# Gate and up projections with tokens stationary, and their product transposed on TensorE

**Trace summary.** One profiled execution on the slowest core, in us unless ns is written; L12 is line 12 of the kernel. 1 busy time (PEld: TensorE's weight loads), 2 busy tenths in 40 slices (PEclk: granted clock), 3 DMA queues, 4 the chain that ended last, 5 costly groups with the idle time before them and its releaser, 6 DMA issues.

```text
span 3632.3 us, 53591 instructions
## 1 busy us (share of the span) xinstructions
PE 3480.5 (96%) x23288; PEld 3204.6 (88%) x23288; DVE 1943.6 (54%) x2476; ACT 1605.3 (44%) x2205; POOL 71.6 (2%) x70
## 2 busy tenths in 40 slices
PE   8999999999899998889999999989999899999998
PEld 8989888878889888679998899879988799989996
DVE  4664554665555647664444444554467544444444
ACT  4564444454543524453444344343455543344443
POOL 0000000000001010000000000000000000000000
PEclk9999999999999999999999999999999999999999
DMA  6455444454442423344555555544433355555554
GB/s 236 157 200 186 151 164 167 161 174 168 147 153 93 151 68 119 128 151 174 185 180 190 186 180 183 184 168 173 167 105 116 140 186 181 179 195 181 182 174 149
DMA packets 83210, 593.31 MB, mean 163 GB/s; under 512 B 9184, under 2 KB 9568, under 8 KB 12192
## 3 DMA queue, kind: packets, MB, share of 16 engines
q1 hardware_dynamic: 80688, 576.23, 45.2%
q0 software_dynamic: 2288, 13.67, 1.0%
HBM read 587.76 MB, written 2.10 MB: 162 GB/s over the span
## 4 chain that ended last, share of the span: by engine, by line
PE 83%; issue 9%; DVE 5%; ACT 2%; POOL 0%; DMA 0%; DVEq 0%; ACTq 0%; POOLq 0%
PE ps L2059 83%; DVE wlo L1248 1%; ACT whi L560 1%; ACT sq L570 0%; DVE l L1394 0%; PE ps L2628 0%; POOL st L449 0%; DVE l L1383 0%; DVE l L1379 0%; DVE l L1378 0%; DVE l L1837 0%; DVE l L1382 0%; DMA xres<-in_x 0%; DVE l L1882 0%; DVE xres L1333 0%
## 5 line engine op out<-in xcount | busy, mean ns | idle before, releaser
L1248 DVE TENSOR_TENSOR wlo<-raw,whi 128x1024 fp32r<-128x1024 f32 x1091 | 1313.8, 1223 | 1271.4 <-ACT whi L560 1269.9
L560 ACT ACTIVATE whi<-raw 128x1024 fp32r<-128x1024 f32 x1091 | 1124.1, 1054 | 948.7 <-PE ps L2059 874.9
L2059 PE MATMUL ps<-xhi,whi 128*128 128x256 f32 (+1 forms) x4976 | 1419.0, 285 | 0.0
L2059 PE MATMUL ps<-xhi,wlo 128*128 128x256 f32 (+1 forms) x4976 | 1409.7, 283 | 0.0
L2059 PE MATMUL ps<-xlo,whi 128*128 128x256 f32 (+1 forms) x4976 | 1409.7, 283 | 0.0
L2059 PEld LDWEIGHTS ps<-xhi,whi 128*128 128x128 f32 (+1 forms) x4976 | 952.5, 191 | 3.2 <-issue 0.7
L2059 PEld LDWEIGHTS ps<-xlo,whi 128*128 128x128 f32 (+1 forms) x4976 | 952.4, 191 | 2.1 <-issue 0.7
L2059 PEld LDWEIGHTS ps<-xhi,wlo 128*128 128x128 f32 (+1 forms) x4976 | 952.0, 191 | 0.7
L2059 PE MATMUL ps<-whi,xhi 128*128 128x512 f32 x1184 | 477.7, 403 | 16.2 <-DVE xlo L1295 7.8
L2059 PE MATMUL ps<-whi,xlo 128*128 128x512 f32 x1184 | 465.0, 393 | 0.0
L2059 PE MATMUL ps<-wlo,xhi 128*128 128x512 f32 x1184 | 464.7, 392 | 0.0
(11 more groups left out here) (320 smaller groups left out, 1832.8 us busy)
## 6 DMA issues: line engine op xcount, KB each, us to landing
raw<-in_ffn_gu SPq DMA_DIRECT2D x176, 1024.0 KB, 5.0
raw<-in_ffn_down SPq DMA_DIRECT2D x88, 1024.0 KB, 5.0
raw<-in_ev_in SPq DMA_DIRECT2D x64, 1024.0 KB, 5.0
raw<-in_ab_in SPq DMA_DIRECT2D x64, 1024.0 KB, 4.9
raw<-in_od_in SPq DMA_DIRECT2D x48, 1024.0 KB, 4.9
raw<-in_nsa_in SPq DMA_DIRECT2D x40, 1024.0 KB, 5.0
raw<-in_ev_out SPq DMA_DIRECT2D x16, 1024.0 KB, 4.9
raw<-in_od_out SPq DMA_DIRECT2D x16, 1024.0 KB, 5.0
```

What stands on the lines that cost most here:

```text
L560: self.e.activation(m.hi[i % NSPLIT][:, 0:w], m.raw[t % NRAW][:, off:off + w], ACT.Copy).then_inc(*self.up("hi", i))
L1248: self.e.tensor_tensor(m.lo[i % NSPLIT][:, 0:w], m.raw[t % NRAW][:, off:off + w], m.hi[i % NSPLIT][:, 0:w].bitcast(F32), SUB).then_inc(*se ...
L2059: return self.e.matmul(out, l, r, start=start, stop=stop, skip_group_check=True)
```

**Old kernel.**

- time, median of 3 runs (lowest, highest): 3634.02 us (3632.85, 3634.28)
- the profiled execution: its time, its span: 3634.16 us, 3632.3 us
- TensorE busy, weight loads busy: 96%, 88% of the span
- VectorE, ScalarE busy: 54%, 44%
- the 16 DMA engines busy, on q1: 45.2%
- chain that ended last, by engine: TensorE 83%, issue 9%, VectorE 5%, ScalarE 2%
- mean granted TensorE clock: 0.984
- silu of one bank (x44), median: 594 ns
- multiply of one bank (x44), median: 684 ns
- copy to `fhh` (x44), subtraction to `fhl` (x44), medians: 632 ns, 692 ns

**Reference program.**

```python
def _swiglu(u, w_gu, w_down):
    gate, up = jnp.split(u @ w_gu, 2, axis=-1)
    return (jax.nn.silu(gate) * up) @ w_down
```

**Modification.** Gate and up go to mode A, so their results have tokens on partitions. Silu and the multiply work on one token half (128 tokens by 512 features) at a time. A new background job transposes the product on TensorE, four 128 x 128 blocks for each token half, into a PSUM bank; ScalarE rounds this bank to `f_hh` and VectorE subtracts for `f_hl`, where before both read the product in SBUF.

```diff
+    def turned(self, tag, i, nb, half):                                  # ScalarE
+        m = self.m
+        yield
+        for tt in range(2):
+            self.wait_ge("f_T", tag, nb, tt)
+            if half:
+                self.wait_ge("acc", "down" + tag, 0, 3)
+            b = self.bank("f_T", tag, nb, tt)
+            self.e.activation(m.f_hh[:, 4 * i:4 * i + 4, tt * 128:(tt + 1) * 128], b.t.rearrange("p (c n) -> p c n", c=4),
+                              ACT.Copy).then_inc(*self.up("f_hi", tag, nb, tt))
+            yield
...
-                for q in range(2):
-                    b = self.bank("acc", "gate" + tag, nb, q)
-                    s = (2 * nb + q) % 4
+                for tt in range(2):
+                    b = self.bank("acc", "gate" + tag, nb, tt)
                     if nb >= 2:
-                        self.wait_ge("f_lo", tag, nb - 2, q)
-                    e.activation(m.f_t[s], b.t, ACT.Silu).then_inc(*self.up("f_silu", tag, nb, q, frees=[b]))
+                        self.wait_ge("f_T", tag, nb - 2, tt)
+                    e.activation(m.f_t[(2 * nb + tt) % 4], b.t, ACT.Silu).then_inc(
+                        *self.up("f_silu", tag, nb, tt, frees=[b]))
                 self.proj(4)
-                for q in range(2):
-                    k = i * 4 + q * 2
-                    s3 = halves(m.f_t[(2 * nb + q) % 4])
-                    self.wait_ge("f_h", tag, nb, q)
-                    if half:
-                        self.wait_ge("acc", "down" + tag, 0, 3)
-                    e.activation(m.f_hh[:, k:k + 2, :], s3, ACT.Copy).then_inc(*self.up("f_hi", tag, nb, q))
+                self.bg(self.turned(tag, i, nb, half))
...
+    def turned(self, tag, i, nb):                                        # VectorE
+        m = self.m
+        yield
+        for tt in range(2):
+            hs = m.f_hh[:, 4 * i:4 * i + 4, tt * 128:(tt + 1) * 128]
+            b = self.bank("f_T", tag, nb, tt)
+            self.wait_ge("f_hi", tag, nb, tt)
+            self.e.tensor_tensor(m.f_hl[:, 4 * i:4 * i + 4, tt * 128:(tt + 1) * 128],
+                                 b.t.rearrange("p (c n) -> p c n", c=4), hs.bitcast(F32), SUB).then_inc(
+                *self.up("f_lo", tag, nb, tt, frees=[b]))
+            yield
...
-                for q in range(2):
-                    k = i * 4 + q * 2
-                    s = m.f_t[(2 * nb + q) % 4]
-                    b = self.bank("acc", "up" + tag, nb, q)
-                    self.wait_ge("acc", "up" + tag, nb)
-                    self.wait_ge("f_silu", tag, nb, q)
-                    e.tensor_tensor(s, s, b.t, MUL).then_inc(*self.up("f_h", tag, nb, q, frees=[b]))
-                    self.wait_ge("f_hi", tag, nb, q)
-                    e.tensor_tensor(m.f_hl[:, k:k + 2, :], halves(s), m.f_hh[:, k:k + 2, :].bitcast(F32), SUB).then_inc(
-                        *self.up("f_lo", tag, nb, q))
+                self.wait_ge("acc", "up" + tag, nb)
+                for tt in range(2):
+                    s = m.f_t[(2 * nb + tt) % 4]
+                    b = self.bank("acc", "up" + tag, nb, tt)
+                    self.wait_ge("f_silu", tag, nb, tt)
+                    e.tensor_tensor(s, s, b.t, MUL).then_inc(*self.up("f_h", tag, nb, tt, frees=[b]))
+                self.bg(self.turned(tag, i, nb))
...
+    def turned(self, tag, nb):                                           # TensorE
+        m = self.m
+        yield
+        for tt in range(2):
+            b = self.take("ps", "f_T", tag, nb, tt)
+            self.wait_ge("f_h", tag, nb, tt)
+            for i in range(4):
+                t = self.e.transpose(b.t[:, i * 128:(i + 1) * 128],
+                                     m.f_t[(2 * nb + tt) % 4][:, i * 128:(i + 1) * 128], m.ident)
+            t.then_inc(*self.up("f_T", tag, nb, tt))
+            yield
...
-                self.project(("gate" + tag, nb), f"ffn_gu{layer}", range(nb * 4, nb * 4 + 4), "B", x)
-                self.project(("up" + tag, nb), f"ffn_gu{layer}", range((11 + nb) * 4, (11 + nb) * 4 + 4), "B", x)
-            h = lambda k: ("f_lo", tag, blocks[0] + k // 4, k % 4 // 2)
+                self.project(("gate" + tag, nb), f"ffn_gu{layer}", range(nb * 4, nb * 4 + 4), "A", x)
+                self.project(("up" + tag, nb), f"ffn_gu{layer}", range((11 + nb) * 4, (11 + nb) * 4 + 4), "A", x)
+                self.bg(self.turned(tag, nb))
+            h = lambda k: ("f_lo", tag, blocks[0] + k // 4, 1)
```

**Forecast.** The prediction took TensorE to bound the kernel where the change acts, its matmuls starting without a gap. From 3634 us it took 56 us for fewer starts and added 23 us for transposes: 3601 us, range 3590 to 3622 us.

**After the run.** The edit saved 0.94% of the run time.

| | before | after |
|---|---|---|
| time, median of 4 runs (lowest, highest) | 3633.43 us (3632.69, 3634.28) | 3599.08 us (3598.45, 3599.76) |
| ratio of the times, 95% interval | | 0.9906 (0.9894, 0.9917) |
| the profiled execution: its time, its span | 3634.16 us, 3632.3 us | 3598.45 us, 3596.6 us |
| mean granted TensorE clock | 0.984 | 0.985 |

The kernel is 34 us, 0.9%, faster. From the page of the kernel after: busy time by engine, the chain that ended last, and TensorE's groups of matmuls (busy us, mean ns of one, idle before).

A forecast was written before the change was run, and what follows sets the result against it.

The forecast's parts named there:

- the switch between matmuls: Gate and up on TensorE: the same columns stream, but the switch comes half as often; 0.0133 us saved for each of 4224.
- The gain: Gate and up: 0.2267 us for each 512-column matmul against 0.2400 us for two of 256; 4224 x 0.0133 = 56 us.
- The transposes: Added on TensorE in gate and up: 44 groups of four, about 0.52 us each with the return, 23 us in all.
- The product in time: Transposes come two weight pieces (5.4 us) into the next projection; the two multiplies take 0.7 us each, so no wait.
- The doubt: Gate and up might run at the down projection's 0.2333 us: gain 28 us, net 5 us, kernel 3629 us.
- The path to a slower kernel: Gate and up at the slower pace, each transpose group costing 1.04 us: 3634 - 28 + 46 = 3652 us; chance of slower 0.05.

**Why the prediction was right.**

The forecast was 3601 us, range 3590 to 3622; the kernel takes 3599.08 us, against 3633.43 us before.

**The main cause.** The kernel is 34 us faster because gate and up start half as many matmuls, worth 56.2 us, and the added transposes take back only 20.3 us. TensorE's list is the path in the feed-forward layers: in the last one it is busy for the whole 753.5 us before and 735.5 us after, at the full clock. The change halves the number of matmuls in gate and up, and of the weight loads that go with them one for one, with the same columns streamed: one start of 512 columns takes 0.2267 us, two of 256 take 0.2400 us. With each 512-column matmul cut into two of 256, tokens still stationary, the kernel took 3652.7 us, 53.6 us more, and the pace was 0.1200 us a matmul again: the number of starts is the cause, not the swap of operands. Whether a start's 0.013 us is owed to the matmul or to its weight load is not shown. The forecast spoke of the switch between matmuls; but the weight loads too were on record without a gap before (210.91 of 211.00 us in gate and up), and the cut doubled both.

**The gain, said to be 56 us** (4224 matmuls at 0.2267 us in place of pairs at 0.1200 us). With the transposes left out, and no other step of the program shifted, the two layers were 28.1 us shorter each than before, 56.2 us together. The step that carried it, taking the pace from the first layer's projections because they have the same stationary tiles (xhi and xlo, the high and low part of the activations) and the same stream of weights, held: 33 starts in 7.48 us, 0.2267 us each.

**The transposes, said to cost 23 us** (44 groups of 0.52 us). Leaving them out saved 20.6 us (3578.5 us against 3599.1 us). A group costs 0.47 us in the timeline, a little less than said: the guess had put four transposes at 0.44 us and the return at 0.08 us, and they took 0.36 us and 0.11 us.

**The product in time.** It was said that the multiplies would be done before TensorE comes to the transposes, two weight pieces (5.4 us) into the next projection. The profile shows no idle time of TensorE before any of the 176. In a block of the first layer that the change touches, the two multiplies ran from 1721.6 to 1722.9 us and the first transpose started at 1726.9 us. The first block of that layer did both groups at once, one piece in, and there too the product was ready (multiplies from 1677.2 to 1678.5 us, transposes from 1679.7 us).

**The doubt, the slower pace of the down projection (0.2333 us).** The forecast named it but could not say why it would not hold for gate and up. It goes with the stationary tile: with xhi and xlo as its stationary operand in place of the product's tiles, the down projection ran at 443 matmuls in 100 us instead of 430, and the kernel took 3585.0 us. A further run showed how near the doubt was: with xhi and xlo placed elsewhere in the partition, and the same instructions, gate and up ran slower by 0.0064 us a matmul and the changed kernel took 3629.2 us, only 4 us less than the kernel before. The kernel before was not run with the tiles moved, so what the change would bring there is not measured.

**The path to a slower kernel (3652 us)** needed both the slower pace and a group at 1.04 us. Neither came: the pace was 0.2267 us, the group 0.47 us.

The sum of the measured parts is 56.2 - 20.3 = 35.9 us by the windows. The fourth layer, untouched, was 1.6 us longer and the short stretches around the layers 1.4 us shorter, so the span of the profiled executions fell by 35.7 us; the medians of the times differ by 34.4 us.

**What to carry to other kernels.**

Where TensorE is the path and its list has no gaps, count starts as well as columns: two matmuls of 256 columns (0.2400 us) cost more than one of 512 (0.2267 us), and a transposition on the same engine has to be paid from that difference. Take the pace from rows with the same stationary tile in the same place, not only of the same shape. When a part is cut out for an experiment, look at the stages that the edit does not touch too: here a dropped job put 13.1 us into another layer, and the whole time alone would have said that the transposes cost 7.4 us.

**What the runs showed of the hardware.**

Start to start, at a granted clock of 1.00 (the level of 2.4 GHz), a float32r matmul (the type of the rounded high and low parts) takes 0.2267 us for 512 columns with xhi or xlo stationary, and 0.1200 us for 256, whether the activations or the weights are stationary. If the columns' part is proportional, two times 0.1200 less 0.2267 leaves 0.0133 us a start, and the run with cut matmuls gave 0.0130 us. A start is a matmul with its weight load; no run here has the one without the other. The split is an estimate for these two lengths only: the float32 transposes, of 128 columns each, took 0.36 us for four, 0.09 us each, where it would give 0.067 us. The Trainium skill, "TensorE: Matmul & The Clock Gate", section "Wait — 56ns, not 53.3ns?", gives a fixed cost of about 2.5 ns a matmul once the clock is at 2.4 GHz. By that figure 4224 fewer starts would bring an estimated 10.6 us, less than the transposes cost; this case's rows show five times as much a start, and the measurement decides.

Four 128 x 128 float32 transposes inside a stream of projections cost 0.47 us with the return, and the granted clock of the last layer, with 22 such groups, is 1.00.

Not expected: the place of a tile changes the pace. Moving xhi and xlo from byte 98432 to 193984 of the partition, as the program lays them out, took gate and up 0.0064 us a matmul slower, and the matmuls of 256 columns in which xhi and xlo move and the weights are stationary about 0.002 us faster (0.1179 us against 0.1200 us). The down projection, with the product's high and low parts fhh and fhl stationary, takes 0.2333 us a matmul. A shift of these by 64 bytes, which puts fhh a whole number of 128-byte steps from xhi, changed nothing (431 matmuls in 100 us against 430), and fhh was as slow at byte 110784 (432), a stretch where xlo had been fast, as at 143552. What decides was not found.
